# A decoder layer on one core: 512-column projections, v projected by tokens for four heads at a time, an early scatter, and bias tables first

## The chip, the cores and the metric

One Trainium2 chip, of which the kernel uses one core. The metric is device microseconds of one execution, as the median of several runs. TensorE, VectorE, ScalarE and GpSimd each have their own instruction queue; SyncE (SP) issues most DMAs.

## The reference

Batch 1, 256 tokens, width 2048, one layer, all fp32:

1. RMSNorm, then one input projection (2048 to q, k and v of 16 heads of 128 columns), then three kinds of attention with a shared table of relative-position biases: 6 heads with a sliding window of 128 and a learned sink ("swa", two k/v groups of three q heads each), 4 "moba" heads (with 256 tokens there is a single block, so they are plain causal heads), and 6 "diff" heads, where softmax of the first 64 columns of q and k, minus lambda times the softmax of the other 64, multiplies v, and the output is normed again. All outputs go through a 2048 x 2048 output projection and are added to x.
2. RMSNorm, a router (the best of 4 groups, the best 2 of its 8 experts), and for each token the weighted sum of its two experts, each `silu(x w1) * (x w3)` times w2 with 2048 x 512 matrices. Added to h.
3. `sigmoid(RMSNorm(h) W_gate) * (p W_proj)` with W_gate 2048 x 2048, added; then a last RMSNorm.

## The kernel before, in words

Activations lie transposed: h is [128 partitions, 16 chunks k, 256 tokens]. A dense matrix product is done in fp32r with the weights and the activations each split into a rounded part and a rest: `hi` (ScalarE, `split_hi`, L694) and `lo` (VectorE, `split_lo`, L897) of the weights, `uhi` and `ulo` of the activations. Three passes, hi times uhi, hi times ulo, lo times uhi, add up in one bank of PSUM.

**Projections.** `PROJ` lists 40 blocks of 128 columns, in the order q, k, v of each head in `ORDER` (swa and diff heads in turn, then the four moba heads; a swa head brings its group's k and v only if it is the first of the group). Each block is 1 MB of w_in, loaded by SP into one of 8 slots (`fill_dense`), split, and multiplied in `project` (L1316 to L1327): the weights are the stationary side, the 256 tokens move, 48 matmuls a block, blocks in turn in banks 0 and 1. The first two blocks are done pass by pass (`first_projections`, L1298), with the two matmuls of `bias_tables` (L1291) between them. ScalarE copies q and v out of the banks (L712), VectorE k (L948, L951), k times the tokens' 1/rms. v comes out with tokens along the columns, so `transpose_v` (L1344) turns it by TensorE, and ScalarE takes it with 1/rms as scale (L720).

**Heads.** `START[a]` is the projection step at which head a's logits are issued, two steps or more behind the head before. Then come, one step later, `transpose_probs` (L1366), two later `times_v` (L1372, three matmuls with probs as the stationary side), and three later `transpose_out` (L1382) on the output that VectorE has scaled by the softmax's sum (`take_out`, L999). All of it stands between projection blocks in TensorE's queue, and in the same written order j = 0, 1, 2... in ScalarE's and VectorE's. The scale 1/rms of the tokens comes from squares of the transposed x by ScalarE (L706), folded by GpSimd (L630) and summed by TensorE (`token_sums`, L1329) at step `NORM_AT` = 4, and is spread over the partitions (`spread_rstd`). The bias tables: two matmuls make one row of 384 values per head, VectorE copies them, SP stores them to DRAM (L535), spreads them over 128 rows for all 16 heads (L539), and GpSimd loads each head's skewed window (`load_bias`).

**Output projection.** 16 more blocks (`out_heads`, L1390) with y, split in yhi and ylo, as the moving side, 48 matmuls each; VectorE adds each to h (`add_out`, L1028), and `route` adds the router's product for that chunk. The last head's steps stand inside the first three blocks. As slots come free SP also loads the first expert's weights and the gate's small operands (w_ple, pT) (L553 to L582).

**Experts.** `four_experts` handles four experts: 32 slots of tokens per expert, gathered by matmuls, w1 and w3 in quarters (`w13_quarter`, L1517) with four column groups at once, silu by ScalarE's exponential and VectorE's 1 + e, reciprocal and product (L1176 to L1180), w2 (L1566), the outputs copied to o4 by VectorE and ScalarE, and at the end of the four a scatter by 16 fp32 matmuls of 256 columns (L1574 to L1584) whose results VectorE adds to h (L1191). 12 MB of weights per expert stream through a ring of 16 slots in the order of `LOADS_MID`, and of `LOADS_LAST` for the last four experts.

**Gate.** 16 blocks of 24 matmuls with 512 columns: h's parts ghi and glo are stationary, weights move (`gate`, L1595), two banks per quarter (`GATE_BANK`). Then sigmoid, product, norm and output.

Of the kernel before, what the change touches and what calls it, by code (L numbers as in the profile page):

```python
# [27 lines left out]
P = 128  # L28
D = 2048
S = 256  # L30
# [46 lines left out]
LOADS_LAST = LOADS_END  # L77
# [52 lines left out]


def head_plan():
# [4 lines left out]
    plan, own = [], 0  # L137
    for a in ORDER:
        if a < SWA_HEADS:
            g = a // (SWA_HEADS // SWA_KV)  # L140
            blocks = [("q", a * HD)]
            if a % (SWA_HEADS // SWA_KV) == 0:
                blocks += [("k", kv_cols + g * HD), ("v", kv_cols + (SWA_KV + g) * HD)]
            plan.append(("swa", 2, blocks))
            continue
        kind, base, n, h = (("moba", moba, MOBA_HEADS, a - SWA_HEADS) if a < SWA_HEADS + MOBA_HEADS else
                            ("diff", diff, DIFF_HEADS, a - SWA_HEADS - MOBA_HEADS))
        plan.append((kind, own % 2, [(b, base + (i * n + h) * HD) for i, b in enumerate("qkv")]))
        own += 1
    return plan  # L150


STEPS = head_plan()
PROJ = []
NEED = []
START = []
for _i, (_kind, _kv, _blocks) in enumerate(STEPS):
    for _b, _col in _blocks:
        PROJ.append((_b, _col, _i % 2 if _b == "q" else _kv))
# [4 lines left out]
V_BLOCKS = [n for n, _block in enumerate(PROJ) if _block[0] == "v"]  # L164
# [23 lines left out]

def fills_before(slot, n0, n1):
# [20 lines left out]
GATE_BANK = [(0, 1), (5, 6), (2, 3), (0, 1)]  # L210
# [3 lines left out]
DENSE_BANK = [0, 1]  # L214
# [3 lines left out]
SUM_BANK = {0: 3, 1: 4}  # L218
# [4 lines left out]
def layer(nc, A, out):  # L223

    with ExitStack() as ctx:
# [31 lines left out]
        uhi = place("uhi", [P, KT, S], U_AT, F32R)  # L257
        ulo = place("ulo", [P, KT, S], U_AT + 16 * KB, F32R)
        yhi = place("yhi", [P, HEADS, S], Y_AT, F32R)
        ylo = place("ylo", [P, HEADS, S], Y_AT + 16 * KB, F32R)  # L260
        ghi = place("ghi", [P, KT, S], Y_AT, F32R)
        glo = place("glo", [P, KT, S], Y_AT + 16 * KB, F32R)
        x_sq = place("x_sq", [P, KT, S], Y_AT)
# [28 lines left out]
        rs = sb("rs", [P, 2, TT])  # L292
        part_sums = sb("part_sums", [P, 2, TT, NG])
# [33 lines left out]
        qkv = {b: [att[:, 512 * i:512 * i + 256], att[:, 512 * i + 256:512 * i + 512]] for i, b in enumerate("qkv")}  # L327
        qkv["k"].append(att[:, 1536:1792])
        qkv["v"].append(att[:, 1792:2048])
# [3 lines left out]
        v_raw = att[:, 3456:3712]  # L333
# [41 lines left out]
        esig, sig1, sig, hmul = (work[:, 768 + P * i:896 + P * i] for i in range(4))  # L375
# [10 lines left out]
        x_loaded = [sem(f"x_loaded{i}") for i in range(X_PIECES)]  # L386
        w0_loaded = sem("w0_loaded")
# [12 lines left out]
        qv_taken = sem("qv_taken")  # L400
# [4 lines left out]
        acc_ready = [sem(f"acc_ready{i}") for i in range(2)]  # L405
        sums_ready = [sem(f"sums_ready{i}") for i in range(2)]
# [8 lines left out]
        rows_spread = sem("rows_spread")  # L415
        bias_loaded = [sem(f"bias_loaded{i}") for i in range(2)]
        v_filled = sem("v_filled")
# [37 lines left out]
        esig_ready = sem("esig_ready")  # L455
# [5 lines left out]
        scatter_filled = sem("scatter_filled")  # L461
        scatter_taken = sem("scatter_taken")
# [40 lines left out]

        def block_done(eng, n):

            eng.wait_ge(dense_ready, n + 1)
# [5 lines left out]
        def _(sp):  # L512
# [11 lines left out]
            sp.dma_start(choice, A["choice"]).then_inc(table_loaded, 16)  # L524
            sp.wait_ge(table_masked, 1)
            sp.dma_start(table[0:BUCKETS, :], A["rel_bias"]).then_inc(table_loaded, 16)
# [3 lines left out]
            sp.dma_start(router[:, :, :], A["router"].rearrange("p (k e) -> p k e", e=NR)).then_inc(router_loaded, 16)  # L530
            for n in range(3, 6):
                fill_dense(n)
            for i, (h0, h1) in enumerate(((0, SWA_HEADS), (SWA_HEADS, HEADS))):
# [1175 lines left out]
```

## Time and profile before

| | us |
|---|---|
| median of 3 runs | 1410.02 (1409.95 to 1411.97) |
| the profiled execution, its own time | 1411.74 |
| its span | 1409.9 |
| TensorE matmul busy | 1087.4 (77%) |
| VectorE busy | 470.0 (33%) |
| ScalarE busy | 283.7 (20%) |
| GpSimd busy | 64.1 (5%) |
| moved by DMA | 492.77 MB, mean 349 GB/s |

In the rows below, times are microseconds from the span's start. PE is TensorE, DVE VectorE, ACT ScalarE. PEclk is the clock that was granted to TensorE as a share of 2.4 GHz. A digit of the slices is a share in tenths. In a timeline a matmul's duration overlaps with the next one's, so what one costs is read from the distance of starts. An fp32 matmul leaves two records, an fp32r matmul or a transpose one. What stands in brackets behind an instruction is its engine's idle time before it and what ended that.

### The profile page before, as it was taken

The numbers are of one execution on the slowest core, as the hardware profiler recorded it, in microseconds if no ns is written. First come the engines' busy times: TensorE is split into PE (matmuls) and PEld (weight loads), VectorE is DVE, ScalarE is ACT, GpSimd is POOL, SyncE is SP. The second block draws the span as 40 slices with busy tenths as digits, with TensorE's granted clock in tenths as the row PEclk, the third lists the DMA queues.
The fourth block names the chain that finished last, engine by engine and source line by source line (L and its number), as shares of the span: only waits on it lengthen the run. The fifth ranks groups of instructions, "written<-read, shape, count | busy, mean of one in ns | idle before, by whom it ended". The sixth has DMA issues, their size and how long they took to land.

```text
span 1409.9 us, 21858 instructions
## 1 busy us (share of the span) xinstructions
PE 1087.4 (77%) x9534; PEld 754.8 (54%) x9534; DVE 470.0 (33%) x798; ACT 283.7 (20%) x473; POOL 64.1 (5%) x72
## 2 busy tenths in 40 slices
PE   8999999999997776586485576567558657755997
PEld 7999999999963442252252243224225223412885
DVE  7666575453431211131031021113103112111864
ACT  6445454432111000000000000000000000001652
POOL 3200000033200000000000000000000000000000
PEclk9999999999999887797898798889879778878999
DMA  9844445467599999999999999999999999999731
GB/s 345 306 173 162 158 162 184 151 242 304 190 397 427 435 425 433 431 430 428 428 430 432 431 431 428 432 431 431 429 430 435 430 432 423 427 427 424 297 108 60
DMA packets 36280, 492.77 MB, mean 349 GB/s; under 512 B 4171, under 2 KB 6363, under 8 KB 7548
## 3 DMA queue, kind: packets, MB, share of 16 engines
q1 hardware_dynamic: 35452, 489.80, 83.8%
q0 software_dynamic: 768, 2.10, 0.5%
q8 instruction: 46, 0.75, 0.2%
q14 instruction: 14, 0.11, 0.0%
HBM read 489.76 MB, written 5.27 MB: 351 GB/s over the span
## 4 chain that ended last, share of the span: by engine, by line
PE 51%; DMA 42%; DVE 4%; issue 2%; ACT 1%; DVEq 0%; SPq 0%; POOL 0%; POOLq 0%; ACTq 0%
DMA ring_a<-in_w 27%; DMA ring_y<-in_w 12%; PE bank L1524 9%; PE bank L1600 5%; PE bank L1566 5%; PE bank L1324 5%; PE bank L1326 5%; PE bank L1325 5%; PE bank L1513 4%; PE bank L1582 4%; PE bank L1397 2%; PE bank L1399 2%; PE bank L1398 2%; DMA bias_rows<-bias_row 1%; DMA ring_a<-in_w_out 1%
## 5 line engine op out<-in xcount | busy, mean ns | idle before, releaser
L1524 PE MATMUL bank<-ring_a,tokT 128*32 128x256 f32 x2048 | 162.8, 485 | 118.1 <-DMA ring_a<-in_w 118.1
L1524 PEld LDWEIGHTS bank<-ring_a,tokT 128*32 128x32 f32 x2048 | 76.6, 137 | 206.6 <-DMA ring_a<-in_w 138.6
L897 DVE TENSOR_TENSOR wlo<-ring_a,whi 128x2048 fp32r<-128x2048 f32 x71 | 165.9, 2347 | 50.0 <-ACT whi L694 50.0
L1324 PE MATMUL bank<-uhi,whi 128*128 128x256 f32 x608 | 175.2, 288 | 0.0
L1326 PE MATMUL bank<-uhi,wlo 128*128 128x256 f32 x608 | 172.0, 283 | 0.0
L1325 PE MATMUL bank<-ulo,whi 128*128 128x256 f32 x608 | 171.9, 283 | 0.0
L1177 DVE TENSOR_SCALAR work<-work 128x128 f32<-128x128 f32 x32 | 7.3, 227 | 449.6 <-ACT work L792 449.6
L694 ACT CAST whi<-ring_a 128x2048 fp32r<-128x2048 f32 x71 | 135.2, 1907 | 92.2 <-DMA ring_a<-in_w_out 35.9
L792 ACT ACTIVATE work<-bank 128x128 f32<-128x128 f32 x32 | 8.9, 277 | 609.9 <-PE bank L1524 609.9
L1324 PEld LDWEIGHTS bank<-uhi,whi 128*128 128x128 f32 x608 | 116.5, 192 | 0.1
L1325 PEld LDWEIGHTS bank<-ulo,whi 128*128 128x128 f32 x608 | 116.5, 192 | 0.0
L1326 PEld LDWEIGHTS bank<-uhi,wlo 128*128 128x128 f32 x608 | 116.4, 191 | 0.0
L1524 PE MATMUL bank<-ring_u,tokT 128*32 128x256 f32 x1024 | 76.4, 456 | 48.1 <-DMA ring_u<-in_w 41.3
L1186 DVE COPY o<-bank 32x512 f32<-32x512 f32 x64 | 43.8, 684 | 174.6 <-PE bank L1566 173.5
L1524 PE MATMUL bank<-ring_y,tokT 128*32 128x256 f32 x1024 | 71.1, 437 | 37.7 <-DMA ring_y<-in_w 37.7
L1524 PEld LDWEIGHTS bank<-ring_u,tokT 128*32 128x32 f32 x1024 | 36.0, 130 | 83.2 <-DMA ring_u<-in_w 45.5
L1566 PE MATMUL bank<-ring_a,diag 128*32 128x512 f32 x504 | 77.4, 768 | 3.1 <-ACT diag L796 3.0
L1524 PEld LDWEIGHTS bank<-ring_y,tokT 128*32 128x32 f32 x1024 | 35.6, 124 | 75.5 <-DMA ring_y<-in_w 48.2
L1397 PE MATMUL bank<-yhi,whi 128*128 128x256 f32 x256 | 73.8, 288 | 0.0
L1513 PE MATMUL bank<-work,hp 128*128 128x128 f32 x512 | 64.7, 283 | 10.3 <-DVE work L1161 9.0
L1399 PE MATMUL bank<-yhi,wlo 128*128 128x256 f32 x256 | 72.4, 283 | 0.0
L1398 PE MATMUL bank<-ylo,whi 128*128 128x256 f32 x256 | 72.4, 283 | 0.0
(204 smaller groups left out, 1304.5 us busy)
## 6 DMA issues: line engine op xcount, KB each, us to landing
ring_a<-in_w SPq DMA_DIRECT2D x24, 4096.0 KB, 32.7
ring_a<-in_w SPq DMA_DIRECT2D x45, 2048.0 KB, 30.2
ring_u<-in_w SPq DMA_DIRECT2D x24, 2048.0 KB, 30.2
ring_y<-in_w SPq DMA_DIRECT2D x24, 2048.0 KB, 33.3
ring_u<-in_w SPq DMA_DIRECT2D x12, 4096.0 KB, 30.1
ring_y<-in_w SPq DMA_DIRECT2D x12, 4096.0 KB, 35.0
ring_a<-in_w_in SPq DMA_DIRECT2D x40, 1024.0 KB, 5.0
ring_a<-in_w_out SPq DMA_DIRECT2D x16, 1024.0 KB, 4.8
```

The lines of the kernel that those rows point to most:

```text
L694: nc.scalar.copy(hi_of(n)[:, :], staging(n)).then_inc(whi_ready, 1)
L897: V.tensor_tensor(lo_of(n)[:, :], staging(n), hi_of(n)[:, :].bitcast(F32), ALU.subtract)\
L1324: mm(o, hi[:, k, :], uhi[:, k, :], start=k == 0, stop=False)
L1325: mm(o, hi[:, k, :], ulo[:, k, :], start=False, stop=False)
L1326: last = mm(o, lo[:, k, :], uhi[:, k, :], start=False, stop=k == KT - 1)
L1397: mm(o, hi[:, a, :], yhi[:, a, :], start=i == 0, stop=False, skip_group_check=True)
L1398: mm(o, hi[:, a, :], ylo[:, a, :], start=False, stop=False, skip_group_check=True)
L1399: last = mm(o, lo[:, a, :], yhi[:, a, :], start=False, stop=ends and i == upto - 1, skip_group_check=True)
L1513: last = mm(bank[2 + i % 2][:, k * P:(k + 1) * P], hp[:, t, 4 * i + k, :], sel[:, t, :], start=t == 0, stop=t == TT - 1)
L1524: last = mm(bank[x % 2][SLOTS * j:SLOTS * (j + 1), 0:2 * P] .rearrange("p (m f) -> p m f", m=2), tokT[:, 4 * quarter + k, SLOTS * x:SLOTS ...
L1566: last = mm(bank[5 + x % 2][SLOTS * q:SLOTS * (q + 1), :], hidT[:, SLOTS * j:SLOTS * (j + 1)], w[:, q * 512:(q + 1) * 512], start=j == 0, ...
L1600: return mm(bank[GATE_BANK[q][t]][:, :], of_g[:, k, t * P:(t + 1) * P], w, start=k == 0 and of_w is hi_of and of_g is ghi, stop=k == KT - ...
```

## The change

Six things change; the first three belong together.

1. *512 columns.* uhi and ulo lie in one tile u2 (yhi and ylo in y2, ghi and glo in g2), and hi times both is one matmul of 512 columns, `both_sums`, whose halves go to the two halves of a bank; lo times uhi adds to the first half. VectorE adds the halves: for q and k in `take_block` by a `tensor_reduce` over the pair (k then gets its 1/rms in a second instruction), for the output in `add_out` by two additions. ScalarE no longer takes q.
2. *v by tokens for four heads.* v is no block of a head any more. Three groups of four blocks (`V_STEP`: behind head 0's q and k, ahead of head 6's, behind head 12's) each hold the v of four heads. `project_v` makes u the stationary side and moves 512 weight columns, 24 matmuls a block, in bank 7 and one dense bank. ScalarE takes all four with two activations (`take_v`). They are kept in `v_part`, inside y2 where the last four heads' y will lie. `transpose_v` is gone.
3. *v stationary.* For swa and moba heads VectorE scales probs by the softmax's sum, and `times_v` has v as the stationary side and probsT moving (256 and 128 columns), straight into the bank of the transposed output. Their `take_out` and `transpose_out` go. Diff heads keep both. `START[a]` is now `max(START[a-1] + 2, NEED[a])`, so with v gone some heads' logits follow their own k block directly. In `logits` the maps of a diff head are issued in turn by token tile.
4. *Bias tables first.* ScalarE issues the loads of the tables; `bias_tables` stands ahead of block 0; ScalarE copies the rows and stores them, between its second and third piece of uhi. SP spreads the first six heads of the order ahead of block 5, the rest behind block 6. The squares come from x by tokens (2 MB more, loaded behind block 3), by two ScalarE instructions that also sum; GpSimd's folding and the first token sums go.
5. *Early scatter.* In the last four experts the first three are scattered behind the last one's first quarter (`scatter`), and the last expert by 16 matmuls on 32 rows each in four row groups, to eight banks (`LAST_BANK`), from copies of 256 columns by VectorE alone. `LOADS_LAST` loads the last two slots one by one. `GATE_BANK` changes, and the gate waits for `ghi_ready` 2 ahead of its first matmul.
6. *Sigmoid.* silu uses ScalarE's sigmoid and leaves VectorE two steps fewer.

```diff
-LOADS_LAST = LOADS_END
+LOADS_LAST = LOADS_END[:-1] + [(FILLS_IT - 2, 1), (FILLS_IT - 1, 1)]
...
+V_HEADS = 4
+V_STEP = {0: (0, False), 6: (1, True), 12: (2, False)}
...
+    _own = [[(_b, _col, _i % 2 if _b == "q" else _kv)] for _b, _col in _blocks]
+    if _i in V_STEP:
+        _g, _ahead = V_STEP[_i]
+        _own.insert(0 if _ahead else len(_own), [("v", _g, _n) for _n in range(V_HEADS)])
+    for _unit in _own:
+        UNIT += [UNIT[-1] + 1 if UNIT else 0] * len(_unit)
+        PROJ += _unit
     NEED.append(len(PROJ))
-    START.append(len(PROJ) + 2 if _i == 0 else max(START[-1] + 2, len(PROJ)))
-OUT_AT = [n + 3 for n in START]
+    START.append(max(START[-1] + 2 if START else 0, len(PROJ)))
+OUT_AT = [n + 2 + (step[0] == "diff") for n, step in zip(START, STEPS)]
...
-GATE_BANK = [(0, 1), (5, 6), (2, 3), (0, 1)]
+GATE_BANK = [(2, 5), (3, 6), (0, 1), (2, 5)]
+LAST_BANK = [(2, 3, 4, 7), (5, 6, 0, 1)]
...
+            fill_dense(3)
+            sp.dma_start(x_tok[:, :, :], A["x_tok"].rearrange("p (t d) -> p t d", t=TT)).then_inc(x_tok_loaded, 16)
+            fill_dense(4)
+            half = FIRST_BIAS // 2
             for i in range(2):
                 sp.wait_ge(rows_stored[i], 16)
+            spread_rows(0, 0, half)
+            spread_rows(0, HEADS - DIFF_HEADS, HEADS - DIFF_HEADS + half)
+            fill_dense(5)
...
+            act.dma_start(choice, A["choice"]).then_inc(table_loaded, 16)
+            act.wait_ge(table_masked, 1)
+            act.dma_start(table[0:BUCKETS, :], A["rel_bias"]).then_inc(table_loaded, 16)
...
+                if i == PIECES // 2:
+                    for b, n in enumerate((SWA_HEADS, HEADS - SWA_HEADS)):
+                        act.wait_ge(rows_filled, b + 1)
+                        nc.scalar.copy(rows_t[0:n, b * REL:(b + 1) * REL], bank[5 + b][0:n, 0:REL])\
+                            .then_inc(rows_copied, 1)
...
+                        nc.scalar.activation(x_tok[:, t, :], x_tok[:, t, :], ACT.Square, accum_out=x_sums[:, t:t + 1])\
+                            .then_inc(x_squared, 1)
...
+                for t, b in enumerate((V_BANK, bank_no(V_ENDS[g]))):
+                    last = nc.scalar.activation(v_part[g % 2][:, :, t * P:(t + 1) * P],
+                                                bank[b][:, :].rearrange("p (n d) -> p n d", n=V_HEADS), ACT.Copy,
                                                 scale=rstd[:, 0, t:t + 1])
...
-                    nc.scalar.activation(esig, bank[x % 2][:, 0:P], ACT.Exp, scale=-1.0).then_inc(esig_ready, 1)
+                    nc.scalar.activation(sig, bank[x % 2][:, 0:P], ACT.Sigmoid).then_inc(sig1_ready, 1)
...
+            def take_block(n):
+                b, _, buf = PROJ[n]
+                if b == "v":
+                    return
+                dst = qk[b][buf]
+                block_done(dve, n)
+                last = V.tensor_reduce(dst, by_sum(bank_no(n)), AX.X, ALU.add)
                 if n == K_BLOCKS[0]:
+                    last.then_inc(k0_copied, 1)
+                elif b == "k":
+                    link(last)
+                    V.tensor_tensor(dst, dst, rbc[:, :], ALU.mult).then_inc(k_taken, 1)
+                else:
+                    last.then_inc(q_taken, 1)
...
+                    for t, (k0, k1) in enumerate(((0, P), (P, 3 * P))):
+                        last = V.tensor_scalar(probs[:, 0, k0:k1], probs[:, 0, k0:k1], rden[:, t:t + 1],
+                                               None, ALU.mult)
...
-                V.tensor_tensor(h[:, m, :], bank[OUT_BANK[m % 4]][:, 0:S], h[:, m, :], ALU.add).then_inc(h_ready, 1)
+                with_hi, with_lo = halves(OUT_BANK[m % 4])
+                link(V.tensor_tensor(h[:, m, :], with_lo, h[:, m, :], ALU.add))
+                V.tensor_tensor(h[:, m, :], with_hi, h[:, m, :], ALU.add).then_inc(h_ready, 1)
...
-                    mm(o, hi[:, k, :], uhi[:, k, :], start=k == 0, stop=False)
-                    mm(o, hi[:, k, :], ulo[:, k, :], start=False, stop=False)
-                    last = mm(o, lo[:, k, :], uhi[:, k, :], start=False, stop=k == KT - 1)
+                    both_sums(b, hi[:, k, :], u2[:, :, k, :], k == 0, k == KT - 1)
+                    last = mm(bank[b][:, 0:S], lo[:, k, :], uhi[:, k, :], start=False, stop=k == KT - 1,
+                              skip_group_check=True)
...
+            def project_v(n):
+                for kk in range(KT // V_HEADS):
+                    k = KT // V_HEADS * i + kk
+                    for of_w, of_u in ((hi_of, uhi), (hi_of, ulo), (lo_of, uhi)):
+                        w = of_w(n)[:, kk * GROUP:(kk + 1) * GROUP]
+                        for t, b in enumerate((V_BANK, bank_no(n))):
+                            last = mm(bank[b][:, :], of_u[:, k, t * P:(t + 1) * P], w,
...
+                if STEPS[a][0] != "diff":
+                    mm(bank[6][:, 0:S], v[:, 0:P], probsT[:, 0:S], start=True, stop=False, skip_group_check=True)
+                    mm(bank[6][:, P:S], v[:, P:2 * P], probsT[:, S:S + P], start=False, stop=True, skip_group_check=True)\
+                        .then_inc(outT_ready, 1)
+                    return
...
+                        if last_it and x == QUAD - 1 and quarter == 0:
+                            scatter(QUAD - 1)
...
+                for i in range(4):
+                    if i % 2 == 0:
+                        pe.wait_ge(last_o4, i // 2 + 1)
+                    for q in range(QUAD):
+                        rows = slice(SLOTS * q, SLOTS * (q + 1))
+                        last = mm(bank[LAST_BANK[i // 2][q]][:, (i % 2) * S:(i % 2 + 1) * S], o4[rows, i * P:(i + 1) * P],
+                                  selgT4[rows, :], start=True, stop=True)
...
+                if n == 0:
+                    pe.wait_ge(ghi_ready, 2)
```

## Rows read from the trace of the kernel before

**Rows 1.** The page, part 2: the span in 40 slices of 35.2 us.

```profile
PE   8999999999997776586485576567558657755997
...
DMA  9844445467599999999999999999999999999731
GB/s 345 306 173 162 158 162 184 151 242 304 190 397 427 435 425 433 431 430 428 428 430 432 431 431 428 432 431 431 429 430 435 430 432 423 427 427 424 297 108 60
```

**Rows 2.** Chain of waits: start us, us, what.

```profile
53.58 0.55 PE bank L1369 x3
...
281.32 0.43 PE bank L1363 x2
...
394.45 1.93 PE bank L1524 x32
...
1263.43 35.69 DMA ring_y<-in_w
```

**Rows 3.** Timeline, TensorE, behind block 1: start us, us, instruction.

```profile
27.95 0.28 PE L1324 MATMUL bank<-uhi,whi 128*128 128x256 f32 x1
...
28.31 0.28 PE L1324 MATMUL bank<-uhi,whi 128*128 128x256 f32 x1
```

**Rows 4.** The chain of waits, gate phase.

```profile
1356.80 32.70 PE bank L1600 x144
```

**Rows 5.** Timeline, TensorE, two heads.

```profile
114.84 0.61 PE L1363 MATMUL bank<-att 64*128 64x256 f32 x4
115.38 0.49 PE L1377 MATMUL bank<-att 128*128 128x128 f32 x2
...
116.15 0.38 PE L1350 MATMUL bank<-cst,att 128*128 128x128 f32 x2
...
122.12 0.38 PE L1387 MATMUL bank<-cst,att 128*128 128x128 f32 x2
122.34 0.49 PE L1369 MATMUL bank<-cst,att 128*128 128x128 f32 x3
```

**Rows 6.** Timeline, VectorE, the first weight splits.

```profile
16.50 2.29 DVE L911 TENSOR_TENSOR wlo<-ring_a,whi 128x2048 fp32r<-128x2048 f32 x1
18.70 2.29 DVE L897 TENSOR_TENSOR wlo<-ring_a,whi 128x2048 fp32r<-128x2048 f32 x1
```

**Rows 7.** Timeline, VectorE, a head pair, and copies of 512 columns.

```profile
101.98 0.35 DVE L961 SCALAR_TENSOR_TENSOR att<-bank,rs,work 128x128 f32<-128x128 f32 x1 [0.30 <-PE bank L1363]
...
103.54 0.42 DVE L1006 COPY att<-bank 128x256 f32<-128x256 f32 x1
...
106.22 0.16 DVE L980 TENSOR_TENSOR small<-small 128x2 f32<-128x2 f32 x1
...
119.87 0.55 DVE L988 TENSOR_SCALAR att<-att,small 128x128 f32<-128x128 f32 x2
...
1347.52 1.28 DVE L1241 COPY ht<-bank 128x512 f32<-128x512 f32 x2
```

**Rows 8.** Windows, 175 to 200 us: busy us (instructions), PEclk, DMA, GB/s.

```profile
175.00:200.00 25.00, 25.00 (x211) 24.48 (x210) 18.18 (x37) 13.57 (x26) 2.01 (x4) 1.00 0.49 174
```

**Rows 9.** The chain of waits, output blocks.

```profile
319.74 14.79 DMA ring_a<-in_w_out
```

**Rows 10.** Timeline, TensorE and ScalarE, behind the last expert transfer.

```profile
1299.16 1.92 PE L1566 MATMUL bank<-ring_y,diag 128*32 128x512 f32 x16 [1.22 <-DMA ring_y<-in_w]
1301.89 7.74 PE L1582 MATMUL bank<-work,o 128*128 128x256 f32 x32 [0.81 <-DVE o L1186]
...
1313.15 1.98 PE L1600 MATMUL bank<-wlo,ghi 128*128 128x512 f32 x8
...
1302.35 1.90 ACT L694 CAST whi<-ring_a 128x2048 fp32r<-128x2048 f32 x1
```

**Rows 11.** Windows in the last experts, columns as in rows 8.

```profile
1257.50:1259.00 1.50, 0.00 (x0) 0.00 (x0) 0.00 (x0) 0.00 (x0) 0.00 (x0) 1.00 0.97 415
...
1260.50:1262.00 1.50, 1.50 (x20) 0.79 (x16) 0.00 (x0) 0.00 (x0) 0.00 (x0) 0.50 1.00 426
```

More of the change, by code:

```diff
@@ L186, in slot_no, with bank_no, before_in_bank @@
     return 4 + n % 4 if NARROW <= n < N_HEAD else n % 8
+def bank_no(n):
+    return UNIT[n] % 2
+def before_in_bank(n):
+    return max(m for m in range(n) if UNIT[m] < UNIT[n] and bank_no(m) == bank_no(n))
 def fills_before(slot, n0, n1):
@@ L374, in layer @@
         selgT = work[:, 512:768]
-        esig, sig1, sig, hmul = (work[:, 768 + P * i:896 + P * i] for i in range(4))
+        sig, hmul = (work[:, 768 + P * i:896 + P * i] for i in range(2))
+        selg4 = work[:, 1024:1280].rearrange("p (t c) -> p t c", t=TT)
+        selgT4 = rbc[:, :]
         hid, hidT = diag[:, 0, :], diag[:, 1, :]
@@ L1187, in four_experts @@
                                       bank[5 + x % 2][SLOTS * q:SLOTS * (q + 1), :]).then_inc(o4_dve, 1)
-                for i in range(8):
-                    dve.wait_ge(scatter_filled, it * 8 + (i + 1))
-                    hc = h[:, 2 * i:2 * i + 2, :]
-                    V.tensor_tensor(hc, bank[2 + i % 2][:, :].rearrange("p (k t) -> p k t", k=2), hc, ALU.add)\
-                        .then_inc(scatter_taken, 1)
+                    if last_it and x == QUAD - 2:
+                        take_scatter()
+                if last_it:
+                    for i in range(8):
+                        q, part = divmod(i, 2)
+                        dve.wait_ge(last_filled, QUAD * part + q + 1)
+                        add_scattered(i, LAST_BANK[part][q])
+                else:
+                    take_scatter()
             V.memset(small[:, 60:61], 0.0).then_inc(scatter_taken, 8)
@@ L1280, in qv_free, with both_sums @@
                 else:
-                    pe.wait_ge(qv_taken, sum(m <= n for m in range(N_PROJ) if m not in K_BLOCKS))
+                    pe.wait_ge(q_taken, sum(PROJ[m][0] == "q" for m in range(n + 1)))
             def project_pass(n, of_w, of_u, k0=0, k1=KT):
                 w = blk(of_w(n))
+                o = halves(bank_no(n))[of_u is ulo]
                 for k in range(k0, k1):
-                    last = mm(bank[DENSE_BANK[n % 2]][:, 0:S], w[:, k, :], of_u[:, k, :],
-                              start=k == 0 and of_w is hi_of and of_u is uhi, stop=k == KT - 1 and of_w is lo_of)
-                return last
+                    last = mm(o, w[:, k, :], of_u[:, k, :], start=k == 0 and of_w is hi_of and of_u is uhi,
+                              stop=k == KT - 1 and (of_w is lo_of or of_u is ulo), skip_group_check=True)
+                return last
+            def both_sums(b, w, moving, start, stop):
+                return mm(bank[b][:, :].rearrange("p (i t) -> p i t", i=2), w, moving, start=start, stop=stop,
+                          skip_group_check=True)
             def bias_tables():
@@ L1529, in w13_quarter, with scatter @@
                     last.then_inc(ring_used, 2)
+                def scatter(x):
+                    for i in range(8):
+                        if i % 2 == 0:
+                            q = i // 2
+                            pe.wait_ge(o4_act if q % 2 else o4_dve, it * (2 * QUAD) + (2 * x - 1 + q // 2))
+                        if i >= 2:
+                            pe.wait_ge(scatter_taken, it * 8 + (8 + i - 1))
+                        for m in (2 * i, 2 * i + 1):
+                            last = mm(bank[2 + i % 2][:, (m % 2) * S:(m % 2 + 1) * S], o4[:, m * P:(m + 1) * P], selgT,
+                                      start=True, stop=True)
+                        last.then_inc(scatter_filled, 1)
                 pe.wait_ge(sel_ready, it + 1)
@@ L1555, in four_experts @@
                             last = nc.tensor.transpose(bank[4][:, t * P:(t + 1) * P], selg[:, t, :], ident)
+                        if last_it:
+                            for t in range(TT):
+                                last = nc.tensor.transpose(bank[4][:, S + t * P:S + (t + 1) * P], selg4[:, t, :], ident)
                         last.then_inc(selgT_filled, 1)
```

372 lines of the change are left out of this document (187 added, 185 removed).

## The prediction

> **What bounds the kernel now.** I read the page's slices first, then the chain of waits in order of time, then each engine's timeline where the diff touches it. The slices divide the span into three regimes. From the twelfth slice (388) to the 37th the DMA row stands at 9 and moves some 430 GB/s; before and after it mostly does not, and there TensorE's row is at 9 [rows 1]. In the middle the chain runs through transfers of expert weights, the last of which ends at 1299.1 (1263.43 + 35.69) [rows 2]. So this stretch has a fixed length: it moves as a block when its beginning moves, and faster arithmetic inside it buys nothing. Its beginning is set by TensorE: step 6 of the projections is entered at 53.6 after a wait of 0.5, the last head's logits start at 281.3, the first expert at 394.45 [rows 2]. Up to there TensorE has work almost without a gap, so each TensorE microsecond removed before 394 should come off the end, and so should each removed after 1299.
>
> **Part by part, on TensorE before the experts.**
>
> Matmuls of 256 columns: blocks take 3 passes of 16, and one k (three matmuls) takes 28.31 - 27.95 = 0.36, 0.120 each [rows 3]. The gate's 512 columns take 32.70 / 144 = 0.2271 each [rows 4]. A 512 and a 256 then cost 0.347 per k instead of 0.36: 5.56 instead of 5.76 a block, 0.205 off. From block 2 on 26 q and k blocks and 16 output blocks have this form: 42 x 0.205 = 8.6. The 12 v blocks become 24 matmuls of 512 columns, 5.45 instead of 5.76: 3.7. Together **-12.3**. The Trainium skill has a rule that speaks against this (TensorE: Matmul & The Clock Gate, "Wait — 56ns, not 53.3ns?"): start to start is columns over 2.4 GHz plus about 2.5 ns. By it a joined pair would save 2.5 ns instead of 13, about 2 us in all instead of 12. The 0.120 and 0.2271 above show some 13 ns per matmul on this kernel, and I take them.
>
> Heads: the v transposes go, 12 times about 0.25; the output transposes of the ten heads that are not diff, 10 times 0.22 (122.12 to 122.34); their product with v goes from three matmuls in 0.77 (115.38 to 116.15) to one of 256 and one of 128 columns, by the same records about 0.67 [rows 5]. With the first token sums (0.4), the pairs of maps next to each other (0 to 0.15 a diff head, 0.4 taken) and the 0.5 wait for head 0's bias, which now has two more blocks of cover: **-7.5**.
>
> Start: bias matmuls move ahead of block 0, into idle time. Before, block 2 starts at 27.95 [rows 3]. VectorE's last ulo piece ended where its first weight split starts, 16.5 [rows 6]; now at about 16.9, for ScalarE's two row copies, block 1's joined pass follows to 20.6, then two passes to 24.4; block 2 must wait until VectorE has done two weight splits (from 18.70, 2.2 each) [rows 6], the lambda work and the first reduction: about 25.2. **-2.7**. What this costs elsewhere: 2 MB of x by tokens in SP's queue and two DMA issues and waits on ScalarE. At the 345 GB/s of the first slice [rows 1] 2 MB are 6 us, so x by tokens lands near 26, ScalarE squares it (two of 2048 columns, 1.9 each) by 30, and the spread of 1/rms is first needed by TensorE near 39. SP now waits for the bias rows ahead of blocks 5 to 7; the queue holds some 26 us of transfers at that point, and block 7 is needed only at 53. I cost both at nothing; without this cover the price would be the lateness of the squares, 0 to 4.
>
> New waits: q and k are now both taken by VectorE, by a reduction over two halves of a bank, 512 values. Nearest row: the copies of 512 columns from PSUM, 1.28 for two; k then gets a multiplication of 256 columns, 0.42 as the copy of that size [rows 7]. Head starts used to have a v block between k and logits. Now, by the order of PROJ, heads 1, 6, 7, 13, 14 and 15 start right behind their own k block, and TensorE stands for reduction and multiplication, 0.65 + 0.04 + 0.4 less the 0.1 by which the logits would have followed anyway: 1.0 each, **+6.0** (bounds: 0.5 if reduction and multiplication overlap the end of the block, 2 if VectorE is late). Queued behind that wait are v's product and the next block; only TensorE suffers. Elsewhere one block of slack remains.
>
> Is VectorE late? Four blocks hold two heads. Work there: four splits 8.9, three takes 2.3, softmax in 1.6 for one map (101.98 to 103.54) and 2.6 for two, a diff output 2.7 with its wait (to 106.22), two ylo 0.8, softmax out 2.6 with the new scaling of probs (0.55, as the two that a diff head has) [rows 7]. That is 21.5 in some 27; it was 18.2 of 25 in the densest stretch [rows 8]. The longest step, a diff head behind its own k, takes 1.0 + 1.1 + 2.6 + 0.4 + 0.8 (exponentials) + 1.7 + 2.2 = 9.8 from the block's end, where TensorE needs 8.2 to the next: late by 1.6, made up in the following step, which holds a take and a split. Cost nothing.
>
> Output blocks: a weight block issued at 319.74 lands 14.8 later, behind 6 MB for the experts, and TensorE waits for it 0.9 [rows 9]. The transfers don't shrink while four blocks do: **+0.9**. The last addition to h has become two, on the path to the router: **+0.4**.
>
> Sum to the first expert: -12.3 - 7.5 - 2.7 + 6.0 + 0.9 + 0.4 = **-15.2**.
>
> **In the experts.** Sigmoid by ScalarE replaces an exponential and two VectorE steps: 0 inside the DMA stretch, whichever way its table load falls (one for each function change, 1.3). The scatter of three of the last four experts moves behind the first quarter of the last one: 7.7 of TensorE [rows 10], where it waits for transfers; quarters two and three land during it and are caught up before the fourth. Nothing.
>
> **Behind the last transfer** (1299.16, call it X) [rows 10]. Half of the last w2 load is now its own, so one group of matmuls is left instead of two: -0.95. The copy is of 256 columns: -0.3. The scatter is 16 matmuls on 32 rows in four row groups; none of this shape is in the trace. Bounds: 7.7 if nothing overlaps, 1.9 if four run together as the expert matmuls in four column groups do; I take 2, as the diff heads' two row groups overlap (two matmuls of 256 columns from 114.84 to 115.38 [rows 5], where one takes 0.48). Then VectorE's eight additions bind, some 0.62 apart: done at X + 7.6 instead of 0.7 behind the old scatter, X + 11.2. ScalarE's split of the first gate block no longer waits for its copies but for the block's landing, X + 2.4 to X + 3.2; with two h splits the gate starts at X + 6 to X + 7 and its first 16 matmuls end at X + 10.5 to X + 11.2, where the continuous run used to start from 1313.15, X + 14.0 [rows 10]. **-3.0** (0 to -4). The Trainium skill gives 3.07 times for four row groups (same page, "Part 3: Packing small matmuls — row/col tiling"); by it the scatter would be 2.5, half a microsecond more. No row here shows it.
>
> Total -18.2. The profiled execution took 1411.74 (span 1409.9 and 1.8 around it): 1393.5. The median of the three runs is 1410.02, 1.7 less, so **1391.8**.
>
> **Rivals.**
> - *Joined matmuls save nothing*: if two loads of weights, not columns, set the 0.36, a pair stays at 0.36 and 42 x 0.205 = 8.6 are lost: 1400.4. For it: the weight loads are busy all the time in this stretch [rows 8]. Against: in the gate the same loads go at 0.227. The Trainium skill's rule above comes out near here too, by a smaller saving. 0.12.
> - *The clock falls ahead of the gate*. In the last experts TensorE idled a stretch of 1.5 and more, and the next burst ran at 0.50, 1.2 instead of 2.4 GHz [rows 11]. New gaps stand at X + 1 and at X + 3.5 to X + 6. If it falls, 16 matmuls take 7.3 instead of 3.6: 3 lost, 1394.8. 0.2.
> - *VectorE becomes the bound* (the slower side). Its margin is 5.5 in 27. If the reduction with a stride of 256 values cost 2.9 instead of 0.64, three of them add 6.8 and with its waits VectorE needs 30 or more per four blocks; every block then waits for wlo. From 2.5 a reduction the whole gain of 18 is spent over the eight such groups; at 2.9 to 3.2 the result is about 1415. Against: VectorE's 512-column copies from PSUM cost 1.25 ns a value [rows 7], and this would be 5. 0.04.
> - *The statistics or block 7 come late*: 2 MB more in a queue already full to 18 us; spread of 1/rms late by 3: 1395. 0.08.
> - *The DMA stretch doesn't move*, because what it waits for at its beginning is transfers: then only the tail's 3 remain, 1407. Against: SP's waits for a slot end on TensorE there. 0.03.
>
> **How the numbers follow.** 0.53 for 1391.8 as summed; rivals as above. The range reaches from 1386 (k waits at half price, start 1 better, tail -4) to 1400.4, which takes in the first, second and fourth rival and leaves out some 0.15. A measurement of this kernel can tell about 0.2%, 2.8 us, from no change. Faster by more: all but the third rival and a part of the fifth, 0.93; within 0.02; slower 0.05.
>
> **What would show it.** Spacing of 0.347 for a 512 and a 256 in the projections; the last head's logits near 269, first expert near 379; six waits of 1.0 at L1362's successor, ended by VectorE; transfers at 430 GB/s from about 368 on and the last landing near 1284; gate running 11 behind it. VectorE idle before its takes says that it is not late; wlo as releaser of TensorE in most blocks would make the prediction wrong, as would a DMA row that starts no earlier, or a k wait of 2.

## The result, and the profile after

The changed kernel takes **1428.44 us** (median of 4 runs, 1427.82 to 1429.93) against 1410.63 of the kernel before beside it: ratio 1.0127, 95% interval 1.0111 to 1.0142. It is slower by 18, where 18 less was forecast. The profiled execution has a span of 1426.0 us. All times below are in microseconds.

The page of the changed kernel, slices of 35.65 us (rows 1 have those of before):

```profile
PE   8579999999999775485476557458457646757997
...
PEclk9799999999999797798898789779879889988999
GB/s 301 269 210 172 168 159 185 158 270 265 159 314 423 436 426 430 426 434 431 429 430 428 437 428 433 426 431 435 429 432 426 435 429 427 425 428 424 335 116 60
```

The second and third digits of the PE row were 99 and are 57; the granted clock is down in the second, and the transfers of the first slices have fallen from 345 and 306 to 301 and 269 GB/s. The loss lies ahead of the middle stretch, in the first 90 us. Two waits of TensorE hold it. Timeline of TensorE in the changed kernel (start, duration, instruction, idle time before it and what ended it; L1449 spreads 1/rms, L1468 transposes the first head's probabilities):

```profile
37.84 0.62 PE L1432 MATMUL bank<-wlo,u 128*128 128x512 f32 x2
51.70 1.22 PE L1449 MATMUL bank<-diag,cst 128*128 128x128 f32 x4 [13.25 <-DVE diag L982]
52.58 2.05 PE L1432 MATMUL bank<-whi,u 128*128 128x512 f32 x4
...
78.14 0.90 PE L1468 MATMUL bank<-cst,att 128*128 128x128 f32 x3 [8.58 <-DVE att L1047]
```

VectorE is named, but it was itself idle. The timelines of ScalarE and VectorE show what for. ScalarE's rounding of blocks 5 and 7 begins when a transfer lands, and all that VectorE has to do for the statistics stands in its queue behind its own part of block 5. The squares are not what was late: ScalarE had both by 29.

```profile
45.98 1.90 ACT L736 CAST whi<-ring_a 128x2048 fp32r<-128x2048 f32 x1 [15.04 <-DMA ring_a<-in_w_in]
...
70.12 1.90 ACT L736 CAST whi<-ring_a 128x2048 fp32r<-128x2048 f32 x1 [19.08 <-DMA ring_a<-in_w_in]
```
```profile
47.91 2.29 DVE L951 TENSOR_TENSOR wlo<-ring_a,whi 128x2048 fp32r<-128x2048 f32 x1 [14.74 <-ACT whi L736]
50.11 0.16 DVE L976 TENSOR_SCALAR sums_t<-x_sums 128x2 f32<-128x2 f32 x1
51.16 0.48 DVE L982 TENSOR_SCALAR diag<-cst,rstd 128x128 f32<-128x128 f32 x2 [0.89 <-POOL rstd L673]
```

Why the blocks land so late is in the timeline of SP's queue (L579 spreads the bias rows, 3 and 3 heads at 15.47, 7 and 3 at 36.76):

```profile
15.47 12.52 SPq L579 DMA_DIRECT2D bias_rows<-bias_row  x2
28.04 7.70 SPq L560 DMA_DIRECT2D ring_a<-in_w_in  x1
35.78 0.44 SPq L588 DMA_DIRECT2D router<-in_router  x1
36.27 0.45 SPq L560 DMA_DIRECT2D ring_a<-in_w_in  x1
36.76 13.12 SPq L579 DMA_DIRECT2D bias_rows<-bias_row  x2
49.92 36.20 SPq L560 DMA_DIRECT2D ring_a<-in_w_in  x9
```

An issue usually takes SP 0.45; here two spreads take 12.5 and block 5, behind them, 7.7. The kernel before spread all 16 heads in one DMA; SP's queue there:

```profile
28.12 0.65 SPq L539 DMA_DIRECT2D bias_rows<-bias_row  x1
```

The windows of the changed kernel say what the transfers did meanwhile (busy us of each engine, then granted clock, DMA share, GB/s):

```profile
28.00:32.00 4.00, 4.00 (x20) 3.30 (x19) 1.13 (x1) 2.94 (x4) 0.00 (x0) 1.00 0.20 76
32.00:36.00 4.00, 4.00 (x19) 3.33 (x18) 1.17 (x1) 0.00 (x0) 0.00 (x0) 1.00 0.20 75
...
44.00:48.00 4.00, 0.00 (x0) 0.00 (x0) 0.09 (x1) 1.90 (x1) 0.00 (x0) 0.50 0.45 177
...
56.00:60.00 4.00, 4.00 (x15) 3.17 (x15) 0.87 (x1) 0.00 (x0) 0.00 (x0) 0.81 0.45 116
```

A share of 0.20 is that of three of sixteen engines with the little beside them, and 75 GB/s is a sixth of the 430 of the middle stretch. Two spreads of 3 heads are 2 x 3 x 128 x 384 x 4 bytes = 1.18 MB, 15.7 us at 75 GB/s. The Trainium skill (DMA: Bandwidth & Descriptors, "Why a DMA increments its semaphore by 16 and not by 1") states that a DMA runs on the largest number of engines up to 16 that divides the sizes of the slowest dimension of both its access patterns. By that rule 16 heads outermost are 16 engines, 3 heads are 3 and 7 heads are 7. The trace agrees for both: 0.20 with the spreads of 3 heads (3/16 is 0.19), and 0.45 at 177 GB/s from 44 to 48, with the spread of 7 heads (7/16 is 0.44). Either way it is 25 GB/s an engine.

The last two windows show the second price: during the wait the granted clock fell to 0.50, TensorE's lower level (1.2 GHz), and it was back only by 60. The third price does not depend on the spreads, and 6.0 of it was forecast: six times TensorE stands for k. The last of the six, in TensorE's timeline:

```profile
297.87 0.28 PE L1413 MATMUL bank<-u,wlo 128*128 128x256 f32 x1
299.48 0.89 PE L1461 MATMUL bank<-att 128*128 128x128 f32 x4 [1.34 <-DVE att L1011]
```

What the rest did, against before: last head's logits at 299.48 (281.32), first expert 413.81 (394.45), last expert transfer used at 1317.81 (1299.16). The stretch between the two last took 904.0 (904.7): it moved as a block. Behind it, 108.2 instead of 110.7.

Timeline, TensorE, the tail of the changed kernel (rows 10 have that of before):

```profile
1317.81 1.06 PE L1687 MATMUL bank<-ring_y,diag 128*32 128x512 f32 x8 [0.29 <-DMA ring_y<-in_w]
1319.42 2.01 PE L1704 MATMUL bank<-rbc,o 32*128 32x256 f32 x32 [0.55 <-DVE o L1260]
1323.89 5.50 PE L1723 MATMUL bank<-whi,g 128*128 128x512 f32 x16 [2.47 <-ACT g L871]
1329.23 1.98 PE L1723 MATMUL bank<-wlo,g 128*128 128x512 f32 x8
```

### The profile page after: what moved, and what is told of

It is laid out like the page before. It is cut to its first block, busy times and chain, and to the rows that moved or that the text cites. A ratio compares the mean times of both kernels' runs of the same rounds, so it can differ in the third digit from the quotient of the medians.

```text
span 1426.0 us, 19676 instructions
## 1 busy us (share of the span) xinstructions
PE 1061.9 (74%) x8524; PEld 697.7 (49%) x8524; DVE 455.2 (32%) x786; ACT 272.0 (19%) x430; POOL 49.2 (3%) x68
## 4 chain that ended last, share of the span: by engine, by line
DMA 52%; PE 41%; SPq 3%; DVE 2%; issue 2%; ACT 1%; POOL 0%; DVEq 0%; POOLq 0%; ACTq 0%
DMA ring_y<-in_w 33%; DMA ring_a<-in_w 12%; PE bank L1377 10%; PE bank L1626 8%; PE bank L1723 5%; PE bank L1413 3%; PE bank L1432 3%; PE bank L1687 2%; PE bank L1615 2%; DMA ring_u<-in_w 2%; SPq L579 2%; PE bank L1505 2%; DMA ring_a<-in_w_gate 2%; PE bank L1643 2%; DMA ring_a<-in_w_in 1%
## 5 line engine op out<-in xcount | busy, mean ns | idle before, releaser
L1377 PE MATMUL bank<-u,whi 128*128 128x512 f32 x432 | 154.1, 403 | 0.0
L1413 PE MATMUL bank<-u,wlo 128*128 128x256 f32 x416 | 116.9, 281 | 0.0
L1377 PE MATMUL bank<-y,whi 128*128 128x512 f32 x256 | 92.6, 405 | 0.0
L1377 PEld LDWEIGHTS bank<-u,whi 128*128 128x128 f32 x432 | 81.8, 189 | 18.0
L1413 PEld LDWEIGHTS bank<-u,wlo 128*128 128x128 f32 x416 | 79.2, 190 | 0.1
L1505 PE MATMUL bank<-y,wlo 128*128 128x256 f32 x256 | 72.0, 281 | 0.0
L1615 PEld LDWEIGHTS bank<-work,hp 128*128 128x128 f32 x512 | 59.0, 192 | 19.7 <-DVE work L1233 11.8
L1723 PE MATMUL bank<-whi,g 128*128 128x512 f32 x256 | 64.3, 399 | 2.5 <-ACT g L871 2.5
L1643 PE MATMUL bank<-work,o 128*128 128x256 f32 x256 | 62.0, 392 | 4.9 <-DVE o L1263 4.8
L1687 PE MATMUL bank<-ring_a,diag 128*32 128x512 f32 x504 | 59.3, 604 | 7.6 <-DMA ring_a<-in_w 4.6
```

What stands on the lines that cost most here:

```text
L1377: return mm(bank[b][:, :].rearrange("p (i t) -> p i t", i=2), w, moving, start=start, stop=stop, skip_group_check=True)
L1413: last = mm(bank[b][:, 0:S], lo[:, k, :], uhi[:, k, :], start=False, stop=k == KT - 1, skip_group_check=True)
L1505: last = mm(bank[b][:, 0:S], lo[:, a, :], yhi[:, a, :], start=False, stop=stop, skip_group_check=True)
L1615: last = mm(bank[2 + i % 2][:, k * P:(k + 1) * P], hp[:, t, 4 * i + k, :], sel[:, t, :], start=t == 0, stop=t == TT - 1)
L1643: last = mm(bank[2 + i % 2][:, (m % 2) * S:(m % 2 + 1) * S], o4[:, m * P:(m + 1) * P], selgT, start=True, stop=True)
L1687: last = mm(bank[5 + x % 2][SLOTS * q:SLOTS * (q + 1), :], hidT[:, SLOTS * j:SLOTS * (j + 1)], w[:, q * 512:(q + 1) * 512], start=j == 0, ...
```

## The experiments

**Theory A**: spreads on 3 and 7 engines hold SP's queue, and weight blocks 5 and 7 behind them land late; the rest of the change does about what was forecast. **Rivals**: the 2 MB of x by tokens do it, whatever the spreads; or joined matmuls and v by tokens are slower than they look. Four kernels test them, one of them the kernel *before* with nothing but its one spread cut up.

**s16**: the same four spreads, with the 128 copies outermost.

```diff
-                sp.dma_start(bias_rows[h0:h1], bias_row[h0:h1, :].unsqueeze(1).broadcast_to([h1 - h0, P, REL]))\
+                sp.dma_start(bias_rows[h0:h1].rearrange("h p r -> p h r"),
+                             bias_row[h0:h1, :].unsqueeze(0).broadcast_to([P, h1 - h0, REL]))\
                     .then_inc(rows_spread[part], 16)
```

> The changed kernel, with one difference: the four spreads of the bias rows name the 128 copies as their outermost dimension instead of the 3, 3, 7 and 3 heads; the bytes, the rows of 1.5 KB and the place in SP's queue are the same. Theory A (a spread over 3 heads runs on 3 of the 16 DMA engines, whose full rings hold up SP and the weights behind it): the DMA share does not stand at 0.20 any more, SP's issues of the spreads take under 1 us each, the waits of TensorE of 13.2 and 8.6 us go, and with them the stretch of low clock behind them; 24 to 27 us less, so 1401 to 1405. Theory B (the 2 MB of x by tokens and the wait for the stored rows make block 5 late, whatever the spread's shape): TensorE still waits over 8 us at step 4 and the time stays above 1415. Theory C (writing DRAM in rows of 1.5 KB is what is slow): the issue goes fast but the weights behind still land late, 1410 to 1420.

Measured: 1405.64 (1403.23 to 1407.66), ratio 0.9957 (0.9942 to 0.9972), just above the expected 1401 to 1405. Swapping two dimensions of the spreads turns a loss of 18 into a gain of 6. The waits of 13.2 and 8.6 shrank to 2.8 and 1.0. SP's queue in s16, same stretch of time, and a window:

```profile
15.35 1.32 SPq L579 DMA_DIRECT2D bias_rows<-bias_row  x2
16.72 0.62 SPq L560 DMA_DIRECT2D ring_a<-in_w_in  x1
17.38 3.20 SPq L589 DMA_DIRECT2D router<-in_router  x1
20.62 2.71 SPq L560 DMA_DIRECT2D ring_a<-in_w_in  x1
23.38 9.59 SPq L579 DMA_DIRECT2D bias_rows<-bias_row  x2
```
```profile
28.00:32.00 4.00, 4.00 (x20) 3.30 (x19) 1.36 (x1) 2.70 (x4) 0.00 (x0) 1.00 1.09 322
```

The first pair of spreads took 1.32 to issue. The second still took 9.59, against the expectation of under 1 each, but with all engines busy and not at a share of 0.20.

**before_split**: the kernel before, `for h0, h1 in ((0, 3), (10, 13), (3, 10), (13, 16))` around its spread; GpSimd's loads of the bias wait for all four pieces, as they waited for the one.

> The kernel before, with its one spread over 16 heads cut into four spreads of 3, 3, 7 and 3 heads at the same place. Theory A: they take some 11 us each for 3 heads (DMA share 0.2) instead of 15.9 for all 16, so that head 0's bias and block 7 come late: TensorE waits 5 to 15 us near step 6, and the kernel is 8 to 18 us slower than before, 1418 to 1428. Theories B and C: nothing changes, within 1 us of before.

Measured: 1431.61 (1429.63 to 1434.49), ratio 1.0147 (1.0129 to 1.0165), above the expected 1428: the cut alone costs 20 us in a kernel that has none of the other edits, nor the 2 MB. A window of before_split:

```profile
30.00:36.00 6.00, 6.00 (x52) 6.00 (x51) 6.00 (x3) 2.85 (x3) 5.84 (x3) 1.00 0.20 75
```

The same share and rate. Here it is not weights but head 0's bias that comes too late, and TensorE stands 19.0 for it.

**s16_unpair**: s16 with both halves of u times hi as two matmuls of 256 columns again.

> As s16, but hi times both is two matmuls of 256 columns again, into the same two halves of the bank. Columns theory: 42 blocks lose 0.2 us each, so 8 to 9 us slower than s16, about 1411. If weight loads and not columns set the pace, it is within 1 us of s16. By a saving of 2.5 ns a matmul it would be 1.8 us slower.

Measured: 1410.96 (1410.05 to 1414.32), 5.3 above s16, ratio 1.0001. The spacing is 0.12 for each of three matmuls, 0.36 per k, where s16 has 0.346 in some blocks and 0.354 in others. Joining pays, and that rival falls; a block of v by tokens takes 5.44, as forecast. The 5.3 holds other things too. At the router's matmuls behind the last output block the two profiles are 2.95 apart (380.37 and 383.32). But up to there s16 stood 0.8 longer at the spread of 1/rms, 0.9 longer behind it and 0.9 longer for an output block (2.3 instead of 1.4), and only in s16 did the clock fall behind that wait, which cost 1.6 more. Without these, joining is worth some 7 in this stretch. Further on the clock fell only in s16_unpair (0.57 from 392 to 396).

**s16_kfirst**: s16 with k projected ahead of q for the diff and moba heads and for the second group of sliding-window heads.

```diff
-                blocks += [("k", kv_cols + g * HD)]
+                blocks.insert(0 if g > 0 else 1, ("k", kv_cols + g * HD))
...
-        plan.append((kind, own % 2, [(b, base + (i * n + h) * HD) for i, b in enumerate("qk")]))
+        plan.append((kind, own % 2, [(b, base + (i * n + h) * HD) for i, b in enumerate("qk")][::-1]))
```

> As s16, and each diff and moba head, and the second swa group, project k ahead of q, so that what logits follow directly is a q block, whose taking is one instruction of VectorE instead of two. If the six waits of 1.33 us in front of logits are the reduction plus the multiplication, each falls to about 0.9 and the kernel is 2 to 3 us faster than s16. If they are mostly semaphore and pipeline latency, it is within 1 us of s16.

Measured: 1401.22 (1399.73 to 1403.03), ratio 0.993 (0.9913 to 0.9946). The six waits fell from 1.33 to 0.78, 8.0 to 4.7; q needs no multiplication behind its reduction. 4.4 is more than the 3.3 of the waits, within the scatter of either: in the profiles the last head's logits come 3.4 earlier (273.63 instead of 277.05), and the first expert another 1.8, because the clock, which fell in s16 behind the wait for an output block, did not fall here. Measured again (**kfirst_again**), it took 1401.42 beside 1412.09, ratio 0.9928 (0.9914 to 0.9942).

> s16_kfirst once more, beside the others of this call: 1401.2, its first measurement, within 1399.5 and 1403.

The next kernels are after the remaining waits of s16: 2.8 at the spread of 1/rms and 1.0 behind it, and 2.3 for an output block.

**after_fills** and **s16_fills**: blocks 5 to 7 and the router's rows issued ahead of both spreads, in the changed kernel and in s16.

```diff
-            fill_dense(4)
+            for n in range(4, 8):
+                fill_dense(n)
```

> The changed kernel, with its spreads still outermost by head (3, 3, 7 and 3 heads), but weight blocks 5, 6 and 7 and the router's rows queued ahead of both spreads. Theory A (the loss is the weight blocks that stand in SP's queue behind spreads that run on 3 or 7 engines): TensorE's waits of 13.2 at block 5 and 8.6 at block 7 and the low clock behind them go, some 20 to 26 us; the spreads themselves still take their 12 us an issue, but head 0's bias is needed only near 60; 1402 to 1409. Theory B (a spread on few engines costs by itself: bandwidth or contention, wherever it stands): 1418 or more, with DMA waits left ahead of the first heads.

> s16 (1405.6) with weight blocks 5, 6 and 7 and the router's rows queued ahead of both spreads. Theory A: the spread of 1/rms (wait of 2.8 at 41.0) and block 7 (1.0 at 57.1) no longer wait for landings; 2 to 4 us off, 1401.5 to 1403.5. Theory C (2 MB of x by tokens alone make these two late, the spreads nothing): same as s16, 1405 to 1406.

Measured: 1425.61 (ratio 1.0101, 1.0086 to 1.0116) and 1406.72 (1404.89 to 1408.84). Theory A's times fell in both. after_fills came out where Theory B had it, 1418 or more with a wait for a landing ahead of the first heads; s16_fills is level with s16. TensorE's longest wait in after_fills:

```profile
75.02 0.90 PE L1466 MATMUL bank<-cst,att 128*128 128x128 f32 x3 [21.54 <-DVE att L1045]
```

The waits for blocks 5 and 7 (13.2 and 8.6) are gone, and one of 21.5 for block 8, now the first behind the spreads, stands in their place; ScalarE waited 31.9 for its landing. The same in small in s16_fills: 3.2 at this place, where s16 had 1.0. So the price is paid by whatever stands behind the spreads, wherever they stand. My reading of Theory A, that it ends with block 7, was wrong.

**after_pool**: the changed kernel's spreads, heads outermost, issued by GpSimd instead of SP.

> The changed kernel, its spreads unchanged in shape (heads outermost: 3, 3, 7 and 3), but issued on GpSimd's queue, so that SP's queue has no spread in it. After the second round, putting blocks 5 to 7 ahead only moved the wait to block 8 (21.5). Theory A1 (SP's queue is what stands: its issue of a spread takes 12 us, and the weights behind are issued late): SP issues all blocks at once, TensorE's waits for blocks 5 to 8 go, 1402 to 1409. Theory A2 (the few DMA engines that carry the spreads are late, and each weight block has a part on them): blocks 5 to 8 land late whoever issues, 1415 to 1430, with waits for landings ahead of the first heads.

Measured: 1416.45 (1416.39 to 1416.95), ratio 1.0035 (1.0022 to 1.0048): inside A2's range, but not by A2's waits. Timelines of SP's queue and of GpSimd in after_pool:

```profile
9.39 120.30 SPq L560 DMA_DIRECT2D ring_a<-in_w_in  x18
```
```profile
16.12 4.48 POOL L668 DMA_DIRECT2D bias_rows<-bias_row  x4 [15.69 <-DMA bias_row<-rows_t]
...
54.05 1.20 POOL L687 DMA_DIRECT2D work<-bias_rows  x2 [15.09 <-DMA bias_rows<-bias_row]
```

The transfers stay near 400 GB/s from 20 to 60, blocks 5 to 8 are in time (the wait at 1/rms is 0.9), so the weights are held only where they stand in one queue with the spreads: A1 for the weights. Whether they are held at SP's issue or in the engines' own queues behind it, this run does not separate: in the changed kernel block 7 was issued from 49.92 on, right behind the second pair, and landed only at 70.12. The spreads themselves, beside weights that now compete with them, are there only at 54, and head 0 waits 13.1 for its bias: a different victim of the same few engines. A1's 1402 to 1409 fell by that.

**s16_late**, **kfirst_late**, **all_four**: the second batch of expert weights behind output block 6 instead of 4 (`if n == NARROW + 6`), in s16, in s16_kfirst, and with k first and blocks 5 to 7 ahead together.

> s16 (1405.6) with the second batch of expert weights (loads 4 to 7 and the early w2 block) issued behind output block 6 instead of output block 4. Theory D (output blocks 5 and 6 stand behind these megabytes in the queue and TensorE waits 2.3 for the one, after which the clock costs 1.8): both go, 1401.5 to 1403.5. Rival E (the transfers are what the first expert waits for, so each microsecond that they start later is lost): no gain or slower, 1405 to 1410, with a wait for DMA in the first expert.

> s16_kfirst with the second batch of expert weights behind output block 6 instead of 4. s16_late came out level with s16. If the transfers that start later are lost to the stretch that DMA sets, level again: 1400 to 1402.5. If s16_late was only unlucky by a low clock in its router, 1398 to 1399.5.

> s16 with k ahead of q (as in s16_kfirst, -4.4), blocks 5 to 7 ahead of the spreads and the later second batch of expert weights. If the four edits add up: 1405.6 - 4.4 - 3 - 4 = 1394, within 1392 to 1397; that is the forecast's own range, and below both kernels. If waits that go are only replaced by the next ones (VectorE, 28 in 27 us with the longest step): 1398 to 1401.

Measured: 1406.78 (s16: 1405.64), 1401.09 (kfirst_again: 1401.42), 1404.8 (1400.69 to 1407.67). None is a gain, and all_four is 3.4 slower than s16_kfirst. The wait moved: in s16 it stands at 335.40 (2.30), in s16_late at

```profile
345.38 0.64 PE L1513 MATMUL bank<-router,h 128*128 128x36 f32 x4 [1.27 <-DVE h L1090]
```

and its profile shows a lower clock in the router instead (0.69 to 0.88 from 376 to 388; in s16 it was 1.00). The first expert began 1.5 earlier (389.96 instead of 391.48) and the last expert transfer was used 1.4 earlier (1294.31 instead of 1295.67), but the first gate block landed where it did (1298.22 and 1298.14), and TensorE waited 3.9 instead of 2.5 for the gate: the gain went in the tail. Why that block did not move with the rest stays open. In all_four the wait at the first head is 3.9, so moving blocks ahead of the spreads cost there what it saved.

**kfirst_xhalf**: s16_kfirst with half of x by tokens, 1 MB instead of 2.

> s16_kfirst with only the first half of x by tokens loaded and squared (1 MB less in SP's queue, 2 us less of ScalarE; the statistics then cover half the columns). If the supply of weights in the first 60 us is what is left of the loss (2 MB that the kernel before did not move), 1 MB is worth 2.4 to 3 us: the wait of 2.2 at the spread of 1/rms goes, 1397.5 to 1399. If these waits are hidden elsewhere, 1400.5 to 1402.

This kernel leaves out half the columns of the attention norm's statistics, so its output is not the reference's. Measured: 1398.05 (1396.7 to 1399.94), ratio 0.9907 (0.9892 to 0.9921): 3.4 under kfirst_again, measured beside it. The wait for 1/rms is gone, and the one behind it is 0.25; the first expert begins at 382.72 instead of 386.91. At the 345 GB/s of the first slice [rows 1] 1 MB is 3.0, which fits; but 2 us of ScalarE's squares went too, and their share was not separated.

s16_kfirst (1401.2, again 1401.4) and kfirst_late (1401.1) are the fastest that compute the whole reference, 0.7% to 0.8% below the kernel before.

## Why the prediction was wrong

**The step that failed** is "SP now waits for the bias rows ahead of blocks 5 to 7; the queue holds some 26 us of transfers at that point, and block 7 is needed only at 53. I cost both at nothing". It looked at when the spreads are issued and never at how long they take and on how many engines. The change has the cut, one DMA of 16 heads into four of 3, 3, 7 and 3, and the chain of waits of the kernel before showed what was at stake, a spread on the path:

```profile
28.12 15.92 DMA bias_rows<-bias_row
```

What the runs showed in its place: spreads on few engines, at 75 GB/s, that hold whatever stands behind them in the queue, here 13.2 and 8.6 of TensorE and the low clock behind. My fourth rival had the right place (statistics, block 7 late), but the wrong load (2 MB) and priced it at 3. By the medians s16 is 22.8 below the changed kernel (23.7 when each is taken against the kernel before beside it); that is this step. The error is one of mechanism, not of size.

What the rest gave, against the terms of the sum:

- *Joined matmuls, v by tokens, -12.3*: the mechanism held, the size not fully. An output block with its router matmuls takes 6.00 where it took 6.20. But the pair has two spacings in s16's timeline, 0.346 per k or 0.354, each over a whole block; at 0.354, in 12 of the 26 q and k blocks and some 5.5 of the 16 output blocks, a block gains 0.1 and not 0.2, which is 2.0 less in all. What decides between them no run shows. The first rival is out: unpairing costs 5.3. The Trainium skill's 2.5 ns per matmul (TensorE: Matmul & The Clock Gate, "Wait — 56ns, not 53.3ns?") is not this kernel's figure: here it is some 13 (0.120 for 256 columns, 0.2271 for 512).
- *Heads, -7.5*: too much, as far as rows were compared. Read from start to start, a moba head's own work (logits, transposes, product with v) was 1.86 before and is 1.54 in s16, the wait for k left out: 0.32 less where 0.57 was forecast, 1.0 over the four. The last head's logits stand at 277.05 in s16, 8.0 behind the 269 of the forecast.
- *Start, -2.7*: held, and a little better. Block 2 starts at 24.66; I had 25.2.
- *k waits, +6.0*: mis-sized, six idle times of 1.33, 8.0. The reduction takes 0.69, not 0.65, the multiplication 0.43, and the logits stand nearly the whole of both. The stand is longer than the idle time: from the last matmul's start to the logits' it is 1.61 (299.48 - 297.87), where two matmuls in a row start 0.12 apart. That is 1.49 each, 9.0 in all.
- *VectorE is not late*: held; no block waits for wlo behind the start, and the third rival, the slower side of the forecast, did not come. The slower side was another mechanism.
- *x by tokens, 0 to 4, taken as 0*: wrong choice between the bounds. In s16 the waits at these places are 2.8 and 1.0, and half of x, with its squares, is worth 3.4 in kfirst_xhalf.
- *Output blocks, +0.9*: mis-sized. The wait is 2.19 (at 357.72) where it was 0.86, and behind it the clock is low: the next block takes 7.76 instead of 6.00. Together 3.1 more than before.
- *Experts move as a block*: held, 904.0 and 904.7; the fifth rival is out.
- *Tail, -3.0*: -2.5. The scatter of 32 rows in four row groups took 2.01, as chosen, against 7.74 [rows 10]. The first 16 gate matmuls took 5.34, not 3.6, at a granted clock of 0.59 from 1324 to 1328: the second rival is half true. In s16_fills and s16_late the wait ahead of the gate was 3.7 to 3.9 instead of 2.5, the 16 matmuls took 6.4, and the tail lasted 110.5 instead of 108.2.

With the spreads mended the sum can be checked: s16's first expert is at 391.48, forecast 379.2, 12.3 late. Of these 3.8 are waits at the first weight blocks, 3.0 the k waits, 2.3 the output block and its clock (2.3 + 1.7, less the 0.9 of the kernel before and the 0.9 forecast), 2.0 the second spacing of the pair and 1.0 the moba heads. Block 2 started 0.8 earlier than forecast in s16, so some 1 stays without a row. So even without the failed step the forecast of 1391.8 would have been 13.8 too low (s16), and the upper end of the range, 1400.4, lies one below s16_kfirst.

## What to carry to other kernels

When one DMA is cut into several, ask of each piece what its outermost dimension is, before asking when it is issued; put a wide one outermost, as s16 did with the 128 copies. Then ask who stands behind it in its queue: a narrow transfer at a wide one's place costs the entries behind it, and moving three of them ahead of it only named the fourth as the one that waits. And when the transfers are busy all the time, price each added megabyte at its transfer time unless a row shows slack at the consumer, not at the issuer.

## What the runs showed of the hardware

- SP's issue is no constant: 0.45 with room, 12.5 for two spreads on few engines and 7.7 for the ordinary block behind them, at a DMA share of 0.20 and 75 GB/s. In s16 two spreads took 9.59 too, but with all engines busy (1.02 and 357 GB/s from 23 to 33). That an issue stands until the engines it needs have room fits both; no view shows the engines one by one.
- A DMA with 3 heads outermost moved 75 GB/s at a share of 0.20, one with 7 heads 177 GB/s at 0.45: 25 GB/s an engine.
- The same narrow spreads issued by GpSimd took 36.4 from issue to use (17.39 to 53.76) beside a queue of weights, but held up none of those.
- A wait of TensorE of 2.30 behind a late output block (s16) was followed by a granted clock of 0.57 over 336 to 340, and one of 2.20 (kfirst_again) by 0.69 over 332 to 336; one of 2.03 at the same place (s16_kfirst) by none, 1.00 over the 4 us behind it. So single profiles of one kernel can differ by the 1.7 that a fall costs here.
- Sixteen matmuls on 32 rows in four row groups (32 records, as the 16 on full rows have) ran in 2.01 where full rows took 7.74, 3.9 times as fast; the Trainium skill has 3.07 for four row groups at 512 columns (TensorE: Matmul & The Clock Gate, "Part 3: Packing small matmuls — row/col tiling"). Here they had 256.
